# Context columns of the dense stages put on the split high/low products, with the weights split in place

## The chip, the cores and the metric

The kernel runs on one core of one Trainium2 chip. The metric is the device time of one execution in microseconds (us). Five engines matter by name: PE (TensorE, matrix products), PEld (the weight loads of TensorE, shown as a row of their own), DVE (VectorE), ACT (ScalarE) and SP (SyncE, which issues the weight transfers). A stage's matmuls write PSUM tiles named `bank`; everything else named below lies in SBUF.

## The reference

One step of a two-layer backbone over 640 tokens of width 1024: 512 latent tokens (`x_sample`) and 128 context tokens (`x_prompt`). Layer 0 mixes with mLSTM and RWKV-7 heads, layer 1 with a Mamba-2 scan. What matters here are the dense products, all in float32:

```python
proj = h @ w_in                                   # layer 0: 1024 -> 3856 columns
out  = jnp.concatenate([ya, yb], -1) @ w_out      # layer 0: 1024 -> 1024
gate, up = jnp.split(h @ ffn_w_in, 2, axis=-1)    # both layers: 1024 -> 2 x 2816
y = (jax.nn.silu(gate) * up) @ ffn_w_out          # both layers: 2816 -> 1024
out = y @ od_w_out                                # layer 1: 2048 -> 1024
```

Context and latent tokens share all weights. The kernel keeps activations transposed, with features on the 128 partitions and the 640 tokens along the free axis: columns `LAT` (0 to 511) are latent, columns `CTX` (512 to 639) are context.

## The kernel before

The program is a list of stages. Every engine runs its part of a stage and then a fence (`L196` and around), so a stage starts when all three compute engines have left the one before. Weights come in *units*: one unit is a slab of up to 1024 x 128 weights, 512 KB, that SP fetches into one of the four slots of `ring` (`fetch`, L220) when the unit that last used the slot is done (`unit_done`). A unit has `kt` slices (8 or 6) of 128 x 128 weights; each slice is the stationary operand of a few products that accumulate in a `bank` pair, 512 latent columns in one bank and 128 context columns in the next.

There are two ways to compute a unit.

- `unit` (L222 to L232) uses plain float32: per slice one product with 512 columns (L230) and one with 128 (L231). The trace shows each float32 product as two MATMUL records with a weight load each.
- `unit_split` (L238 to L254) takes the 512 latent columns in three products of the type float32r, which the trace shows as one record each. Weights and activations are both split into a high part (a copy into float32r) and a low part (the original minus the high part), and the products high·high, high·low and low·high are summed (L250, L251, L252). The 128 context columns stay on one plain float32 product (L253).

The splitting is done by ACT and DVE. For the weights of a unit, ACT writes the high part (`high_of`, L257) and DVE the low part (`low_of`, L260), both into `w_split`, which has two slots in most stages and four in `stage_ffn_in`; ACT waits until the unit that last used a slot is done. For the activations, at a stage's start, ACT copies each 128-row tile (`high_of_rhs`, L265) and DVE subtracts (`low_of_rhs`, L270), 512 columns at a time; PE's first product waits for all low tiles and for the first unit's low weights.

The dense stages, with units and slices:

| stage | way | units x slices |
|---|---|---|
| `stage_even_in` (layer 0 input) | 28 units split, last 4 plain | 28 x 8, 4 x 8 |
| `stage_out` (layer 0 output) | plain | 8 x 8 |
| `stage_ffn_in` (twice) | split | 44 x 8 each |
| `stage_out_wide` as FFN output (twice) | split | 8 x (8 + 8 + 6) each |
| `stage_out_wide` as layer 1 output | split | 8 x 16 |

That makes 928 split slices with the *narrow* tiles (`h_split`: `stage_even_in` and `stage_ffn_in`), 480 with the *wide* ones (`wide_high`, `wide_low`), and 96 plain slices (32 + 64). The input products of the Mamba layer (`stage_ssd`, L1733 and L1734) are plain too and lie outside the change.

In the output stages the loop over outputs has two or four turns. DVE walks through a turn in order: low weights of unit n, then the residual sum of a finished output two units back (L1393). The first low weights of the next turn stand behind the last residual sum of this one.

Of the kernel before, what the change touches and what calls it, by code (L numbers as in the profile page):

```python
# [17 lines left out]
ALU = mybir.AluOpType  # L18
ACT = mybir.ActivationFunctionType
AX_X = mybir.AxisListType.X  # L20
F32 = mybir.dt.float32

# [90 lines left out]
def _build(ctx, nc, a, outs):  # L113
# [20 lines left out]
    x = sb("x", [P, KD, T])  # L134
    ring = sb("ring", [P, 4, KD, P])
# [8 lines left out]
    NSPLIT = 4 * 2 * KD * P + 2 * KD * LATN  # L144
    with nc.sbuf_tensor("below_splits", [P, NAR - NSPLIT], F32):
        with nc.sbuf_tensor("w_split", [P, 4, 2, KD, P], mybir.dt.float32r) as w_split, \
                nc.sbuf_tensor("h_split", [P, 2, KD, LATN], mybir.dt.float32r) as h_split:
            pass

    def over_arena(name, at, shape):  # L150

        with nc.sbuf_tensor(f"{name}_below", [P, at], F32):
            with nc.sbuf_tensor(name, shape, mybir.dt.float32r) as t:
                return t


    wide_at = NAR - NSPLIT + 2 * 2 * KD * P
    wide_high_t = [over_arena(f"wide_high{k}", wide_at + k * LATN, [P, LATN]) for k in range(KF)]
    wide_low_t = [over_arena(f"wide_low{k}", KD * T + k * T, [P, LATN]) for k in range(KF)]
# [74 lines left out]

    narrow_high, narrow_low = (lambda k: h_split[:, 0, k, :]), (lambda k: h_split[:, 1, k, :])
    wide_high, wide_low = (lambda k: wide_high_t[k][:, :]), (lambda k: wide_low_t[k][:, :])

    def unit_split(s, ws, pr, high, low, rhs, v, low_done, first=True, last=True):  # L238

        pe = eng_of["pe"]
        pe.wait_ge(*low_done)
        if first:
            pe.wait_ge(psum_free[pr], v + 1)
        kt = rhs.shape[1]
        for k in range(kt):
            st, en = first and k == 0, last and k == kt - 1
            o = pair[pr][:, LAT]
# [4 lines left out]
        mm.then_inc(unit_done, 1)  # L254
# [4 lines left out]
    def low_of(s, ws, kt=KD):  # L259
        return V.tensor_tensor(w_split[:, ws, 1, 0:kt], ring[:, s, 0:kt], w_split[:, ws, 0, 0:kt].bitcast(F32),  # L260
                               ALU.subtract)
# [206 lines left out]
    def stage_even_in(h, qk, vo, pb, gates):  # L468
        assert top[0] <= NAR - NSPLIT + 2 * 2 * KD * P
# [7 lines left out]
        NSP = 4 + 3  # L477
# [12 lines left out]
        def pe(pe):  # L490
            q, v = u0 // 4, v0 // 2
            pe.wait_ge(hl_s, KD)
            with pe.Fori(0, NSP) as i:
                for s in range(4):
                    unit_split(s, 2 + s % 2, s % 2, narrow_high, narrow_low, h, i * 2 + (v + s // 2), (wl_s, i * 4 + (s + 1)))
            q, v = q + NSP, v + 2 * NSP
            for s, (_, m) in enumerate(last):
                unit(s, q, s % 2, v + s // 2, h, KD, m)

        def act(act):  # L500
            q = u0 // 4

            def high(t, s):
# [5 lines left out]
            def ahead(t, s):  # L509

                high(t + (s + 2) // 4, (s + 2) % 4)
# [19 lines left out]
            for s in range(4):  # L531
                evac(0, q, s, 8 + s, pb, True)
                if s < 2:
                    ahead(q - u0 // 4, s)
            q += 1
            for s, t in ((0, 12), (1, 13)):
                evac(0, q, s, t, pb, True)
            unit_wait(act, q, 2)
# [5 lines left out]
        def dve(dve):  # L544
# [6 lines left out]
            with dve.Fori(0, NSP) as i:  # L551
                for s in range(4):
                    dve.wait_ge(wh_s, i * 4 + (s + 1))
                    low_of(s, 2 + s % 2).then_inc(wl_s, 1)
# [741 lines left out]
    def stage_out(rhs, w, split, gate_at):  # L1296

        per = {1: 4, 2: 2, 3: 4}[len(split)]
        nu = per * len(split)
        u0, v0 = unit0[0], out0[0]  # L1300
        unit0[0] += 8 * len(split)
        out0[0] += 8
        wv = w.rearrange("(k p) n -> p k n", p=P)
        k0 = [sum(split[:n]) for n in range(len(split))]

        def fetches(sp):
            with sp.Fori(0, 8 // per) as i:
                for n in range(nu):
                    o, m = n // len(split), n % len(split)
                    fetch(sp, n % 4, i * (nu // 4) + (u0 // 4 + n // 4),  # L1310
                          wv[:, k0[m]:k0[m] + split[m], bass.ds(i * (per * P) + o * P, P)], split[m], P)

        def pe(pe):
            with pe.Fori(0, 8 // per) as i:
                for n in range(nu):
                    o, m = n // len(split), n % len(split)
                    unit(n % 4, i * (nu // 4) + (u0 // 4 + n // 4), o % 2, i * (per // 2) + (v0 // 2 + o // 2),
                         rhs[:, k0[m]:k0[m] + split[m], :], split[m], P, m == 0, m == len(split) - 1)

        def dve(dve):  # L1320
            with turns(dve, 8 // per, []) as i:
                for o in range(per):
                    n = o * len(split) + len(split) - 1
                    unit_wait(dve, i * (nu // 4) + (u0 // 4 + n // 4), n % 4)
                    for s, c in ((1, LAT), (0, CTX)):
                        xt = x[:, bass.ds(i * per + o, 1), c].rearrange("p o t -> p (o t)")
                        g = mod[:, bass.ds(i * per + (gate_at + o), 1), s:s + 1].rearrange("p o t -> p (o t)")
                        ins = V.scalar_tensor_tensor(xt, pair[o % 2][:, c], g, xt, ALU.mult, ALU.add)
                    ins.then_inc(psum_free[o % 2], 1)

        return pe, (lambda act: None), dve, fetches


# [4 lines left out]
    def stage_out_wide(rhs, w, split, gate_at):  # L1338

        per = {2: 2, 3: 4}[len(split)]  # L1340
# [19 lines left out]
        def pe(pe):  # L1360
            pe.wait_ge(rl_s, r0 + sum(split))
            with pe.Fori(0, nt) as i:
                for n in range(nu):
                    o, m = n // len(split), n % len(split)
                    ks = slice(k0[m], k0[m] + split[m])
                    unit_split(n % 4, n % 2, o % 2, lambda k, k1=k0[m]: wide_high(k1 + k), lambda k, k1=k0[m]: wide_low(k1 + k), rhs[:, ks],
# [3 lines left out]
        def act(act):  # L1370
            high_of_rhs(rhs, wide_high, rh_s)
            with turns(act, nt, []) as i:
                for n in range(nu):
                    act.wait_ge(w_ready[n % 4], q_of(i, n) * 16 + 16)
                    act.wait_ge(unit_done, i * nu + (u0 + 4 + n - 1))
                    high_of(n % 4, n % 2, split[n % len(split)]).then_inc(wh_s, 1)

        def dve(dve):
            low_of_rhs(dve, rhs, wide_high, wide_low, rh_s, rl_s, r0)
            with turns(dve, nt, []) as i:  # L1380
                for n in range(nu + 2):
                    if n < nu:
                        dve.wait_ge(wh_s, i * nu + (w0 + n + 1))
                        low_of(n % 4, n % 2, split[n % len(split)]).then_inc(wl_s, 1)
# [13 lines left out]
    def stage_ffn_in(h, hid, w, name):  # L1398

        assert top[0] + 2 * T <= NAR - NSPLIT  # L1400
# [15 lines left out]
        def pe(pe):  # L1416
            pe.wait_ge(hl_s, KD)
            with pe.Fori(0, turns_n) as i:
                for s in range(4):
                    unit_split(s, s, s % 2, narrow_high, narrow_low, h, i * 2 + (v0 // 2 + s // 2), (wl_s, i * 4 + (s + 1)))  # L1420
# [7 lines left out]
        def act(act):  # L1428
            def high(i, s):
                act.wait_ge(w_ready[s], i * 16 + (u0 // 4 * 16 + 16))  # L1430
                act.wait_ge(unit_done, i * 4 + (u0 + s + 1))
                high_of(s, s).then_inc(wh_s, 1)
# [16 lines left out]
        def dve(dve):  # L1449
            def low(i, s):  # L1450
                dve.wait_ge(wh_s, i * 4 + (s + 1))
                low_of(s, s).then_inc(wl_s, 1)
# [499 lines left out]
    region(lambda: stage_out(cat, a["ev_w_out"][0], (8,), 16))  # L1952

    def ffn(l):
# [4 lines left out]
               lambda: stage_out_wide(hid, a["ffn_w_out"][l], (8, 8, 6), 48 * l + 40))  # L1959
# [11 lines left out]
           lambda: stage_out_wide(yc, a["od_w_out"][0], (8, 8), 48 + 16))  # L1971
# [108 lines left out]
```

## Time and profile before

| | |
|---|---|
| median of 3 runs | 3572.94 us (3570.38 to 3575.9) |
| profiled execution, span | 3571.6 us |
| PE busy | 3069.0 us (86%) |
| PEld busy | 2459.5 us (69%) |
| DVE busy | 1515.4 us (42%) |
| ACT busy | 728.8 us (20%) |
| mean granted TensorE clock | 0.867 of 2.4 GHz |

The span is 1.3 us below the median of the runs. Matmuls are pipelined and their ends are modelled, so the duration in a MATMUL row is longer than the time to the next product; what a product costs in a stream is read from the distance of starts, or from a count of records in a stretch. A clock of 1.00 means 2.4 GHz and 0.50 means 1.2 GHz, the only two levels in this trace.

### The profile page before, as it was taken

How to read it: one execution, taken by the hardware profiler on the slowest of the kernel's cores; microseconds unless marked ns; L12 is line 12 of the kernel's file. 1: busy time of each engine (PE TensorE's matmuls, PEld its weight loads, DVE VectorE, ACT ScalarE, POOL GpSimd, SP SyncE). 2: the span in 40 equal slices, each digit the busy share in tenths (PEclk: the TensorE clock that was granted, in tenths of full speed). 3: DMA queues.
4: the chain of work that ended last, by engine and by line, in shares of the span. 5: the costliest groups of instructions: out<-in, count | busy, mean ns of one | idle time of the engine just before them, and what ended most of it. 6: DMA issues, size and time to landing. Idle time of an engine off the chain costs nothing.

```text
span 3571.6 us, 49794 instructions
## 1 busy us (share of the span) xinstructions
PE 3069.0 (86%) x20104; PEld 2459.5 (69%) x20104; DVE 1515.4 (42%) x2905; ACT 728.8 (20%) x1161; POOL 0.2 (0%) x4
## 2 busy tenths in 40 slices
PE   7799869883999998799989688888887497999897
PEld 6687769763889985588868445555554285888686
DVE  1310655557666562322232336666666513222323
ACT  0321200020111100322221213333333313222211
POOL 0000000000000000000000000000000000000000
PEclk6899556655999977899999889999998698999998
DMA  5122412221000012122212122222222021222121
GB/s 165 41 71 57 118 48 77 75 60 32 5 2 2 2 43 80 42 70 70 70 55 71 37 55 71 72 71 77 73 71 73 7 60 40 71 70 70 56 68 53
DMA packets 404830, 210.10 MB, mean 59 GB/s; under 512 B 13368, under 2 KB 402886, under 8 KB 404550
## 3 DMA queue, kind: packets, MB, share of 16 engines
q1 hardware_dynamic: 345344, 173.36, 16.9%
q10 hardware_dynamic: 59334, 34.66, 3.2%
q8 instruction: 102, 1.67, 0.2%
q14 instruction: 50, 0.41, 0.0%
HBM read 202.32 MB, written 5.67 MB: 58 GB/s over the span
## 4 chain that ended last, share of the span: by engine, by line
PE 73%; DVE 18%; ACT 3%; issue 3%; DVEq 1%; ACTq 1%; DMA 1%
PE bank L250 10%; PE bank L251 9%; PE bank L252 9%; PE bank L253 9%; PE bank L1733 7%; PE bank L377 3%; PE bank L1055 3%; PE bank L230 2%; PE bank L1734 2%; PE bank L443 2%; PE bank L1777 2%; PE bank L1774 2%; PE bank L1107 1%; PE bank L1113 1%; DVE wide_low L270 1%
## 5 line engine op out<-in xcount | busy, mean ns | idle before, releaser
L253 PEld LDWEIGHTS bank<-arena,ring 128*128 128x128 f32 x2816 | 537.3, 191 | 129.0
L253 PE MATMUL bank<-arena,ring 128*128 128x128 f32 x2816 | 545.1, 276 | 0.0
L250 PE MATMUL bank<-h_split,w_split 128*128 128x512 f32 x928 | 450.1, 485 | 65.7 <-DVE w_split L260 65.7
L260 DVE TENSOR_TENSOR w_split<-ring,w_split 128x1024 fp32r<-128x1024 f32 x180 | 214.9, 1201 | 561.3 <-ACT w_split L257 552.4
L1733 PE MATMUL bank<-arena,ring 128*128 128x512 f32 x768 | 410.6, 617 | 2.1 <-ACTq L196 2.1
L251 PE MATMUL bank<-h_split,w_split 128*128 128x512 f32 x928 | 370.2, 399 | 0.0
L252 PE MATMUL bank<-h_split,w_split 128*128 128x512 f32 x928 | 369.3, 398 | 0.0
L257 ACT ACTIVATE w_split<-ring 128x1024 fp32r<-128x1024 f32 x180 | 186.1, 1040 | 729.0 <-PE bank L253 378.4
L250 PE MATMUL bank<-wide_high,w_split 128*128 128x512 f32 x480 | 234.1, 488 | 76.6 <-DVE w_split L260 76.6
L377 PEld LDWEIGHTS bank<-cs_T,ring 128*128 128x128 f32 x1536 | 292.9, 297 | 2.6 <-issue 1.4
L377 PE MATMUL bank<-cs_T,ring 128*128 128x2 f32 x1536 | 288.9, 323 | 2.1 <-ACTq L196 2.1
L1734 PEld LDWEIGHTS bank<-arena,ring 128*128 128x128 f32 x768 | 150.7, 196 | 194.3 <-issue 194.3
L250 PEld LDWEIGHTS bank<-h_split,w_split 128*128 128x128 f32 x928 | 179.4, 193 | 66.3 <-issue 66.3
L1459 DVE TENSOR_TENSOR arena<-arena,bank 128x640 f32 (+1 forms) x44 | 36.1, 821 | 411.3 <-PE bank L253 411.3
L252 PEld LDWEIGHTS bank<-h_split,w_split 128*128 128x128 f32 x928 | 174.7, 188 | 45.0
L1055 PE MATMUL bank<-arena 64*64 64x64 f32 x3520 | 186.5, 224 | 9.1 <-DVE arena L1193 7.1
L252 PE MATMUL bank<-wide_high,w_split 128*128 128x512 f32 x480 | 194.3, 405 | 0.0
L251 PE MATMUL bank<-wide_low,w_split 128*128 128x512 f32 x480 | 191.9, 400 | 0.0
L1055 PEld LDWEIGHTS bank<-arena 64*64 64x64 f32 x3520 | 170.4, 134 | 22.7 <-DVE arena L1193 12.7
L251 PEld LDWEIGHTS bank<-h_split,w_split 128*128 128x128 f32 x928 | 179.6, 194 | 0.0
L1774 PE MATMUL bank<-arena 128*64 128x128 f32 x640 | 74.2, 313 | 96.8 <-DVE arena L1823 96.3
L1734 PE MATMUL bank<-arena,ring 128*128 128x128 f32 x768 | 150.4, 278 | 0.0
(351 smaller groups left out, 4245.2 us busy)
## 6 DMA issues: line engine op xcount, KB each, us to landing
ring<-in_mod_w_dram SPq DMA_DIRECT2D x96, 512.0 KB, 3.7
ring<-in_ffn_w_in_dram SPq DMA_DIRECT2D x88, 512.0 KB, 3.6
ring<-in_od_w_in_dram SPq DMA_DIRECT2D x48, 512.0 KB, 3.8
arena<-cumulative_decays ACTq DMA_DIRECT2D x80, 256.0 KB, 3.5
ring<-in_ffn_w_out_dram SPq DMA_DIRECT2D x32, 512.0 KB, 3.8
ring<-in_ev_w_in_dram SPq DMA_DIRECT2D x30, 512.0 KB, 3.5
ring<-in_od_w_out_dram SPq DMA_DIRECT2D x16, 512.0 KB, 3.8
ring<-in_ffn_w_out_dram SPq DMA_DIRECT2D x16, 384.0 KB, 3.3
```

The costliest lines, as they stand in the source:

```text
L230: E.matmul(pair[pr][0:m, 0:LATN], ring[:, s, k, 0:m], rhs[:, k, LAT], start=st, stop=en)
L250: E.matmul(o, w_split[:, ws, 0, k, :], high(k), start=st, stop=False)
L251: E.matmul(o, w_split[:, ws, 0, k, :], low(k), start=False, stop=False)
L252: E.matmul(o, w_split[:, ws, 1, k, :], high(k), start=False, stop=en)
L253: mm = E.matmul(pair[pr][:, CTX], ring[:, s, k, :], rhs[:, k, CTX], start=st, stop=en)
L257: return A.activation(w_split[:, ws, 0, 0:kt], ring[:, s, 0:kt], ACT.Copy)
L260: return V.tensor_tensor(w_split[:, ws, 1, 0:kt], ring[:, s, 0:kt], w_split[:, ws, 0, 0:kt].bitcast(F32), ALU.subtract)
L377: mm = E.matmul(out, ring[:, s, k, :], cs_T[:, k, :], start=(k == 0), stop=(k == KD - 1))
L1055: mm = E.matmul(out[h, j, :], lhs[h, j, :], rhs[h, j, :], start=True, stop=True)
L1733: E.matmul(pair[pr][:, 0:LATN], ring[:, s, k, :], h[:, k, LAT], start=st, stop=en)
L1734: mm = E.matmul(pair[pr][:, LATN:T], ring[:, s, k, :], h[:, k, CTX], start=st, stop=en)
L1774: E.matmul(o, dx[k % 2][:, hh, :], ee[k % 2][:, hh, :], start=True, stop=n < 2)
```

## The change

Every dense product goes through `unit_split`, and `unit` is gone. Per slice the three float32r products are now issued for both column ranges, latent and context in turn, so six products stand where four stood (three of 512 columns and one plain product of 128). The high weights have four slots (`w_high`), and the low weights are written over the fetched weights themselves (`ring_low` is the same memory as `ring`), so ACT no longer waits for `unit_done` before it writes high weights. The activation tiles are split over all 640 columns; the low tiles are written over the activations. `stage_out` and `stage_out_wide` become one function, so the layer 0 output is split as well, and so are the last four units of `stage_even_in`.

```diff
-    def unit(s, q, pr, v, rhs, kt, m=P, first=True, last=True):
+    def unit_split(s, pr, high, low, kt, v, low_done, first=True, last=True):
         pe = eng_of["pe"]
-        pe.wait_ge(w_ready[s], q * 16 + 16)
+        pe.wait_ge(*low_done)
         if first:
             pe.wait_ge(psum_free[pr], v + 1)
         for k in range(kt):
             st, en = first and k == 0, last and k == kt - 1
-            E.matmul(pair[pr][0:m, 0:LATN], ring[:, s, k, 0:m], rhs[:, k, LAT], start=st, stop=en)
-            mm = E.matmul(pair[pr][0:m, LATN:T], ring[:, s, k, 0:m], rhs[:, k, CTX], start=st, stop=en)
+            for w, x_, s1, s2 in ((w_high, high(k), st, False), (w_high, low(k), False, False),
+                                  (ring_low, high(k), False, en)):
+                for c in (LAT, CTX):
+                    mm = E.matmul(pair[pr][:, c], w[:, s, k, :], x_[:, c], start=s1, stop=s2)
         mm.then_inc(unit_done, 1)
...
-            E.matmul(o, w_split[:, ws, 0, k, :], high(k), start=st, stop=False)
-            E.matmul(o, w_split[:, ws, 0, k, :], low(k), start=False, stop=False)
-            E.matmul(o, w_split[:, ws, 1, k, :], high(k), start=False, stop=en)
-            mm = E.matmul(pair[pr][:, CTX], ring[:, s, k, :], rhs[:, k, CTX], start=st, stop=en)
...
-    def high_of(s, ws, kt=KD):
-        return A.activation(w_split[:, ws, 0, 0:kt], ring[:, s, 0:kt], ACT.Copy)
+    def high_of(s, kt=KD, m=P):
+        return A.activation(w_high[:, s, 0:kt, 0:m], ring[:, s, 0:kt, 0:m], ACT.Copy)
...
-            A.activation(high(k), rhs[:, k, LAT], ACT.Copy).then_inc(high_s, 1)
+            A.activation(high(k), rhs[:, k, :], ACT.Copy).then_inc(high_s, 1)
...
-            V.tensor_tensor(low(k), rhs[:, k, LAT], high(k).bitcast(F32),
+            V.tensor_tensor(low(k), rhs[:, k, :], high(k).bitcast(F32),
...
-                act.wait_ge(unit_done, t * 4 + (u0 + 4 + s - 1))
-                high_of(s, 2 + s % 2).then_inc(wh_s, 1)
+                high_of(s, KD, m).then_inc(wh_s, 1)
...
-    region(lambda: stage_out(cat, a["ev_w_out"][0], (8,), 16))
+    region(lambda: stage_out(cat, narrow_high, narrow_low, a["ev_w_out"][0], (8,), 16))
```

On PE, the first slice of `stage_even_in` reads before as follows (L493 opens the loop over turns, L245 is the wait for the unit's low weights; `h_split` holds both parts of the activations, and `arena`,`ring` are the unsplit ones):

```order
L493 UNCONDITIONAL_BRANCH
L493 ISA
L245 ISA
L250 MATMUL bank<-h_split,w_split 128x512
L251 MATMUL bank<-h_split,w_split 128x512
L252 MATMUL bank<-h_split,w_split 128x512
L253 MATMUL bank<-arena,ring 128x128
```

and in the changed kernel (L234 is the same wait, and all products come from L240):

```order
L234 ISA
L240 MATMUL bank<-h_high,w_high 128x512
L240 MATMUL bank<-h_high,w_high 128x128
L240 MATMUL bank<-h_low,w_high 128x512
L240 MATMUL bank<-h_low,w_high 128x128
L240 MATMUL bank<-h_high,ring_low 128x512
L240 MATMUL bank<-h_high,ring_low 128x128
```

The one plain 128-column product at the end of the slice has become three 128-column products, one behind each 512-column product and with the same weights as that one.

On DVE, the layer 0 output stage stands before directly behind the fence of the stage that ends with L382 (L99 opens the loop over turns, and L1328 is the residual sum of an output):

```order
L382 TENSOR_TENSOR mod<-bank,vec 128x16 [waits dve_chain,unit_done]
L99 UNCONDITIONAL_BRANCH [waits dve_chain,dve_stage_end,act_stage_end,pe_stage_end]
L99 ISA
L1328 ISA [waits unit_done]
L1328 ISA
L1328 SCALAR_TENSOR_TENSOR x<-bank,mod,x 128x512
```

and in the changed kernel (L369 is the old L382, L257 makes the low activations, L247 the low weights, and L1339 is the residual sum):

```order
L369 TENSOR_TENSOR mod<-bank,vec 128x16 [waits dve_chain,unit_done]
L257 TENSOR_TENSOR h_low<-arena,h_high 128x640 [waits dve_chain,dve_stage_end,wide_rhs_high,act_stage_end,pe_stage_end]
L257 TENSOR_TENSOR h_low<-arena,h_high 128x640 [waits wide_rhs_high] x7
L100 UNCONDITIONAL_BRANCH
L100 ISA
L247 TENSOR_TENSOR ring_low<-ring,w_high 128x1024 [waits wide_w_high]
```

Eight activation tiles and the first unit's weights are now split between the fence and the stage's first product; before, that product waited for no work of DVE.

## Rows read from the trace of the kernel before

**Rows 1.** The page's first line.
```profile
span 3571.6 us, 49794 instructions
```

**Rows 2.** The page's chain that ended last, by engine: shares of the span.
```profile
PE 73%; DVE 18%; ACT 3%; issue 3%; DVEq 1%; ACTq 1%; DMA 1%
```

**Rows 3.** Windows, line L251 alone: us, busy and records of PE, PEld; clock; DMA.
```profile
1500.00:1800.00 300.00, 128.42 (x324) 62.21 (x324) 1.00 0.24 71
```

**Rows 4.** Groups by shape: records, busy us, mean ns, idle before and its releaser.
```profile
L253 PE MATMUL bank<-arena,ring 128*128 128x128 f32 x2816 | 545.1, 276 | 0.0
...
L250 PE MATMUL bank<-h_split,w_split 128*128 128x512 f32 x928 | 450.1, 485 | 65.7 <-DVE w_split L260 65.7
...
L250 PE MATMUL bank<-wide_high,w_split 128*128 128x512 f32 x480 | 234.1, 488 | 76.6 <-DVE w_split L260 76.6
...
L251 PEld LDWEIGHTS bank<-h_split,w_split 128*128 128x128 f32 x928 | 179.6, 194 | 0.0
L250 PEld LDWEIGHTS bank<-h_split,w_split 128*128 128x128 f32 x928 | 179.4, 193 | 66.3 <-issue 66.3
...
L257 ACT ACTIVATE w_split<-ring 128x1024 fp32r<-128x1024 f32 x164 | 172.6, 1058 | 608.9 <-DMA ring<-in_ffn_w_in_dram 350.5 <-PE bank L253 258.4
```

**Rows 5.** Timeline of PE in the first `stage_ffn_in`: start us, us, what.
```profile
1600.45 0.28 PE L253 MATMUL bank<-arena,ring 128*128 128x128 f32 x1
1600.48 0.48 PE L250 MATMUL bank<-h_split,w_split 128*128 128x512 f32 x1
1600.80 0.40 PE L251 MATMUL bank<-h_split,w_split 128*128 128x512 f32 x1
1601.04 0.40 PE L252 MATMUL bank<-h_split,w_split 128*128 128x512 f32 x1
1601.27 0.38 PE L253 MATMUL bank<-arena,ring 128*128 128x128 f32 x2
```

**Rows 6.** Timeline of the weight loads in the same slice.
```profile
1600.45 0.19 PEld L250 LDWEIGHTS bank<-h_split,w_split 128*128 128x128 f32 x1
1600.56 0.19 PEld L251 LDWEIGHTS bank<-h_split,w_split 128*128 128x128 f32 x1
```

**Rows 7.** Timeline of PE in the layer 1 output stage: one line, two slices.
```profile
2880.82 0.39 PE L251 MATMUL bank<-wide_low,w_split 128*128 128x512 f32 x1
...
2881.74 0.39 PE L251 MATMUL bank<-wide_low,w_split 128*128 128x512 f32 x1
```

**Rows 8.** Timeline at a turn of that stage, loads then product, idle in brackets.
```profile
2886.98 0.19 PEld L250 LDWEIGHTS bank<-wide_high,w_split 128*128 128x128 f32 x1 [2.75 <-issue]
2887.09 0.19 PEld L251 LDWEIGHTS bank<-wide_low,w_split 128*128 128x128 f32 x1
...
2886.99 0.49 PE L250 MATMUL bank<-wide_high,w_split 128*128 128x512 f32 x1 [2.57 <-DVE w_split L260]
```

**Rows 9.** Timeline of plain loads whose products have two columns.
```profile
1379.35 2.98 PEld L377 LDWEIGHTS bank<-cs_T,ring 128*128 128x128 f32 x26
```

**Rows 10.** Timeline of PE in the plain output stage: two starts, three slices apart.
```profile
1389.80 1.02 PE L230 MATMUL bank<-arena,ring 128*128 128x512 f32 x2
...
1393.05 1.02 PE L230 MATMUL bank<-arena,ring 128*128 128x512 f32 x2
```

**Rows 11.** Timeline at stage starts: layer 0 output, then first `stage_ffn_in`.
```profile
1383.46 2.07 PE L230 MATMUL bank<-arena,ring 128*128 128x512 f32 x2 [0.71 <-ACTq L196]
...
1481.92 4.27 ACT L265 ACTIVATE h_split<-arena 128x512 fp32r<-128x512 f32 x8 [0.18 <-ACTq L196]
...
1488.76 0.79 PE L250 MATMUL bank<-h_split,w_split 128*128 128x512 f32 x1 [21.59 <-DVE w_split L260]
```

**Rows 12.** Groups by shape: two-operand DVE work on 512 and on 640 columns.
```profile
L270 DVE TENSOR_TENSOR wide_low<-arena,wide_high 128x512 fp32r<-128x512 f32 x60 | 36.4, 687 | 3.0 <-ACT wide_high L265 3.0
...
L1459 DVE TENSOR_TENSOR arena<-arena,bank 128x640 f32 x40 | 32.9, 821 | 365.7 <-PE bank L253 365.7
```

**Rows 13.** Windows, the stretch behind a turn: busy of each engine, clock 0.50, DMA.
```profile
2888.20:2891.20 3.00, 3.00 (x10) 2.42 (x10) 0.00 (x0) 0.00 (x0) 0.00 (x0) 0.50 0.00 0
```

More of the change, by code:

```diff
@@ L21 @@
 F32 = mybir.dt.float32
+F32R = mybir.dt.float32r
 P = 128
@@ L134, in _build @@
     x = sb("x", [P, KD, T])
+    with nc.sbuf_tensor("ring_low", [P, 4, KD, P], F32R) as ring_low:
+        pass
     ring = sb("ring", [P, 4, KD, P])
@@ L141, in _build @@
     NAR = 39000
[L144 to L148, printed above, removed]
-    def over_arena(name, at, shape):
[L152 to L159, printed above, removed]
+    def over_arena(name, at, shape):
+        with ExitStack() as below:
+            if at:
+                below.enter_context(nc.sbuf_tensor(f"{name}_below", [P, at], F32))
+            return below.enter_context(nc.sbuf_tensor(name, shape, F32R))
+    W_HIGH_AT = NAR - 4 * KD * P
+    H_HIGH_AT = W_HIGH_AT - KD * T
+    WIDE_HIGH_AT = W_HIGH_AT - KF * T
+    w_high = over_arena("w_high", W_HIGH_AT, [P, 4, KD, P])
+    h_high = over_arena("h_high", H_HIGH_AT, [P, KD, T])
+    h_low = over_arena("h_low", 0, [P, KD, T])
+    wide_high_t = [over_arena(f"wide_high{k}", WIDE_HIGH_AT + k * T, [P, T]) for k in range(KF)]
+    wide_low_t = [over_arena(f"wide_low{k}", KD * T + k * T, [P, T]) for k in range(KF)]
     arena = sb("arena", [P, NAR])
@@ L229, in unit, with low_of @@
             st, en = first and k == 0, last and k == kt - 1
-            E.matmul(pair[pr][0:m, 0:LATN], ring[:, s, k, 0:m], rhs[:, k, LAT], start=st, stop=en)
-            mm = E.matmul(pair[pr][0:m, LATN:T], ring[:, s, k, 0:m], rhs[:, k, CTX], start=st, stop=en)
+            for w, x_, s1, s2 in ((w_high, high(k), st, False), (w_high, low(k), False, False),
+                                  (ring_low, high(k), False, en)):
+                for c in (LAT, CTX):
+                    mm = E.matmul(pair[pr][:, c], w[:, s, k, :], x_[:, c], start=s1, stop=s2)
         mm.then_inc(unit_done, 1)
[L235 to L249, printed above, removed]
-            E.matmul(o, w_split[:, ws, 0, k, :], high(k), start=st, stop=False)
-            E.matmul(o, w_split[:, ws, 0, k, :], low(k), start=False, stop=False)
-            E.matmul(o, w_split[:, ws, 1, k, :], high(k), start=False, stop=en)
-            mm = E.matmul(pair[pr][:, CTX], ring[:, s, k, :], rhs[:, k, CTX], start=st, stop=en)
-        mm.then_inc(unit_done, 1)
-    def high_of(s, ws, kt=KD):
-        return A.activation(w_split[:, ws, 0, 0:kt], ring[:, s, 0:kt], ACT.Copy)
-    def low_of(s, ws, kt=KD):
-        return V.tensor_tensor(w_split[:, ws, 1, 0:kt], ring[:, s, 0:kt], w_split[:, ws, 0, 0:kt].bitcast(F32),
+    def high_of(s, kt=KD, m=P):
+        return A.activation(w_high[:, s, 0:kt, 0:m], ring[:, s, 0:kt, 0:m], ACT.Copy)
+    def low_of(s, kt=KD, m=P):
+        return V.tensor_tensor(ring_low[:, s, 0:kt, 0:m], ring[:, s, 0:kt, 0:m], w_high[:, s, 0:kt, 0:m].bitcast(F32),
                                ALU.subtract)
@@ L468, in stage_even_in @@
     def stage_even_in(h, qk, vo, pb, gates):
-        assert top[0] <= NAR - NSPLIT + 2 * 2 * KD * P
+        assert top[0] <= H_HIGH_AT
         hh_s, hl_s = sem("ei_h_high"), sem("ei_h_low")
@@ L476, in stage_even_in @@
         loops = ((4, 0), (3, 4 * AH * P + 16))
-        NSP = 4 + 3
+        NSP = 4 + 3 + 1
         last = ((3600, P), (3792, P), (3728, 64), (2048, 16))
@@ L490, in pe @@
         def pe(pe):
-            q, v = u0 // 4, v0 // 2
+            v = v0 // 2
             pe.wait_ge(hl_s, KD)
@@ L494, in pe, with high, ahead @@
                 for s in range(4):
[L495 to L498, printed above, removed]
+                    unit_split(s, s % 2, narrow_high, narrow_low, KD, i * 2 + (v + s // 2), (wl_s, i * 4 + (s + 1)))
         def act(act):
             q = u0 // 4
-            def high(t, s):
+            def high(t, s, m=P):
                 act.wait_ge(w_ready[s], t * 16 + (u0 // 4 * 16 + 16))
-                act.wait_ge(unit_done, t * 4 + (u0 + 4 + s - 1))
-                high_of(s, 2 + s % 2).then_inc(wh_s, 1)
-            def ahead(t, s):
-                high(t + (s + 2) // 4, (s + 2) % 4)
+                high_of(s, KD, m).then_inc(wh_s, 1)
+            def ahead(t, s, m=P):
+                high(t + (s + 2) // 4, (s + 2) % 4, m)
             high_of_rhs(h, narrow_high, hh_s)
@@ L532, in act @@
                 evac(0, q, s, 8 + s, pb, True)
-                if s < 2:
-                    ahead(q - u0 // 4, s)
+                ahead(q - u0 // 4, s)
             q += 1
@@ L537, in act @@
                 evac(0, q, s, t, pb, True)
+                ahead(q - u0 // 4, s, last[s + 2][1])
             unit_wait(act, q, 2)
@@ L550, in dve @@
             low_of_rhs(dve, h, narrow_high, narrow_low, hh_s, hl_s)
-            with dve.Fori(0, NSP) as i:
+            with dve.Fori(0, NSP - 1) as i:
                 for s in range(4):
                     dve.wait_ge(wh_s, i * 4 + (s + 1))
-                    low_of(s, 2 + s % 2).then_inc(wl_s, 1)
+                    low_of(s).then_inc(wl_s, 1)
+            for s, (_, m) in enumerate(last):
+                dve.wait_ge(wh_s, 4 * (NSP - 1) + s + 1)
+                low_of(s, KD, m).then_inc(wl_s, 1)
         return pe, act, dve, fetches
@@ L1293, in stage_rwkv_out @@
         return pe, act, dve, fetches
[L1296 to L1331, printed above, removed]
     rh_s, rl_s = sem("wide_rhs_high"), sem("wide_rhs_low")
@@ L1336, in _build, with stage_out @@
     wide_rhs, wide_w = [0], [0]
-    def stage_out_wide(rhs, w, split, gate_at):
-        per = {2: 2, 3: 4}[len(split)]
+    def stage_out(rhs, high, low, w, split, gate_at):
+        per = {1: 4, 2: 2, 3: 4}[len(split)]
         nu = per * len(split)
@@ L1364, in pe @@
                     o, m = n // len(split), n % len(split)
-                    ks = slice(k0[m], k0[m] + split[m])
-                    unit_split(n % 4, n % 2, o % 2, lambda k, k1=k0[m]: wide_high(k1 + k), lambda k, k1=k0[m]: wide_low(k1 + k), rhs[:, ks],
+                    unit_split(n % 4, o % 2, lambda k, k1=k0[m]: high(k1 + k), lambda k, k1=k0[m]: low(k1 + k), split[m],
                                i * (per // 2) + (v0 // 2 + o // 2), (wl_s, i * nu + (w0 + n + 1)),
@@ L1370, in act @@
         def act(act):
-            high_of_rhs(rhs, wide_high, rh_s)
+            high_of_rhs(rhs, high, rh_s)
             with turns(act, nt, []) as i:
@@ L1374, in act @@
                     act.wait_ge(w_ready[n % 4], q_of(i, n) * 16 + 16)
-                    act.wait_ge(unit_done, i * nu + (u0 + 4 + n - 1))
-                    high_of(n % 4, n % 2, split[n % len(split)]).then_inc(wh_s, 1)
+                    high_of(n % 4, split[n % len(split)]).then_inc(wh_s, 1)
         def dve(dve):
-            low_of_rhs(dve, rhs, wide_high, wide_low, rh_s, rl_s, r0)
+            low_of_rhs(dve, rhs, high, low, rh_s, rl_s, r0)
             with turns(dve, nt, []) as i:
@@ L1398, in stage_ffn_in @@
     def stage_ffn_in(h, hid, w, name):
-        assert top[0] + 2 * T <= NAR - NSPLIT
+        assert top[0] + 2 * T <= H_HIGH_AT
         gs = take(2, T)
@@ L1430, in high @@
                 act.wait_ge(w_ready[s], i * 16 + (u0 // 4 * 16 + 16))
-                act.wait_ge(unit_done, i * 4 + (u0 + s + 1))
-                high_of(s, s).then_inc(wh_s, 1)
+                high_of(s).then_inc(wh_s, 1)
             def turn(i, more):
@@ L1451, in low @@
                 dve.wait_ge(wh_s, i * 4 + (s + 1))
-                low_of(s, s).then_inc(wl_s, 1)
+                low_of(s).then_inc(wl_s, 1)
             def turn(i, more):
```

10 lines of the change are left out of this document (6 added, 4 removed).

## The prediction

> **What bounds the kernel now.** I read the chain of waits first, by engine: PE holds 73% of the span of 3571.6 us [rows 1, 2]. So the question is what a dense slice costs on PE. A window inside the first FFN input stage, filtered to one line of the slice, answers it: 324 records of L251 in 300 us at clock 1.00 [rows 3], one slice every 0.926 us. In the layer 1 output stage the same line comes back after 0.92 us [rows 7]. The groups by shape give the number of slices: 928 narrow and 480 wide [rows 4].
>
> Then the timeline of one slice, taken apart by starts [rows 5]. From L251 to L252 pass 0.24 us, from L252 to L253 0.23: that is what one float32r product of 512 columns costs in a stream. L253 is two records in 0.38 us with a mean of 0.276 each [rows 4, 5], so they start 0.10 to 0.11 apart. From the second of them (1600.45) to L251 (1600.80) pass 0.35 us, though only one product, L250, lies between. The loads explain it [rows 6]: the weights of L250 begin to load at 1600.45, when the second L253 record begins, and the next load begins at 1600.56. The products say the same: L251 starts at 1600.80, so L250 cannot have streamed before about 1600.56. A load thus begins only when the product before it has taken up its own weights, and it needs 0.11 us. Behind a product of 512 columns (0.24) it is hidden. Behind a short one it is not: 0.35 is 0.11 of load and 0.24 of stream. The slice is 0.35 + 0.24 + 0.23 + 0.11 = 0.93, as counted.
>
> Is 0.11 the load, or the second plain record, which streams about as long? Two places separate them. Where plain products have only two columns, 26 loads stand in 2.98 us [rows 9]; less the last one's own 0.19, that is 2.79 / 25 = 0.11 each. And behind an idle PE, with no product in front, two float32r loads also start 0.11 apart (2886.98, 2887.09) [rows 8]. So float32r weights load no faster than plain ones.
>
> **The change, part by part.**
>
> *The slice.* The plain context product goes (two records, two loads); three float32r products of 128 columns come, with a load each. That the new context product uses the same weights as the one before it saves nothing: L250 and L251 share their weights today, and each has 928 loads [rows 4]. A context product's load hides behind the 512-column product ahead of it. Its own successor's load does not hide: each 128-column product costs one load time, 0.11, whatever its columns take below that. A pair costs 0.11 + 0.24 = 0.35, the distance that stands in the trace now, and the slice has three pairs: 1.05 us. Narrow: 928 x (1.05 - 0.927) = +114 us. Wide: 480 x (1.05 - 0.92) = +62 us. A 128-column float32r product is nowhere in the trace. From below its stream is a quarter of 0.233, 0.058; from above it is what two plain records take, 2 x 0.108 = 0.217. I take "at most 0.11", since one record of 512 costs what 512 columns at 2.4 GHz would (0.213) plus 0.02, and one record of 128 by that scale is half a load. Both ends return below as rivals.
>
> *The plain slices.* Three of them take 3.25 us in the layer 0 output [rows 10], 1.083 each. With 1.05 instead, 96 slices (64 there, 32 at the end of the layer 0 input) give back 96 x 0.033 = -3 us.
>
> *Splitting 640 columns instead of 512.* It stands before the first product of its stage, with PE idle. DVE is the slower of the pair. Its work on 512 columns takes 0.687 and on 640 columns 0.821 [rows 12]: +0.134 a tile. Tiles: 3 x 8 narrow, 2 x 22 and 16 wide, 84 in all: +11 us.
>
> *The layer 0 output.* Its first product came 0.71 us behind the fence [rows 11]. It now waits for eight tiles and the first unit's weights. In the FFN input, which has just this prelude, the first product comes 6.84 us behind ACT's first copy (1481.92 to 1488.76) [rows 11]; with 8 x 0.134 more that is 7.9, so about +7.6 against today. Its loop has two turns, and behind DVE's wait for the last output of a turn stand the residual sum and then the next turn's low weights, for which PE waits: 2.57 us where the trace has such a turn [rows 8]. Behind such an idle PE the clock is at 0.50 for 3 us [rows 13], half of which is lost; the old start ran cold too, so I count +1 in all. Together +11 us.
>
> *Edits at nothing.* Four slots for the high weights take away ACT's wait for PE: 258 us of idle time before its weight copies [rows 4]. PE covers that: in the 300 us of rows 3 no wait of PE is left to remove, and the copies take 1.06 us a unit against 8 slices of 0.93. If the cover were gone, each unit would cost at most that copy. What stays late at a turn is DVE's order, which is unchanged. Low weights written over `ring` move no transfer, since the slot was freed by `unit_done` and still is; the units get longer, so transfers have more time. ACT's larger copies at a stage's start run ahead of DVE's.
>
> *Sum.* 114 + 62 - 3 + 11 + 11 = +195 us, against the profiled span of 3571.6; that span lies 1.3 us under the median of the runs shown, so 3572.9 + 195 = 3768, and I say 3769 with the roundings carried along.
>
> **A rule that speaks for the other sign.** The trace has float32r loads at 0.19 us a record like plain ones [rows 4, 6] and 0.11 apart [rows 8, 9]. The Trainium skill's "TensorE: Matmul & The Clock Gate", section "Weight-path perf modes — Fast Weight Load (FWL) and DoubleRow", has loads of 128 weights in a type other than FP32 go by a fast path, measured at about twice the speed; if float32r counts as such a type, a context step would be about 0.06 by estimate and the kernel faster, as in the second rival. No row here shows such a load.
>
> **The rivals.**
>
> *A narrow float32r product is slow in itself.* It passes its columns four times, as two plain records of 128 do. For it: nothing in the trace, but no row excludes it. A context step is 0.217, the slice 3 x (0.217 + 0.233) = 1.35: 928 x 0.423 + 480 x 0.43 + 96 x 0.267 + 22 = +647 us, 4220.
>
> *Faster: the load between a context product and the next latent one is hidden* (a quick load, or one that starts while the 512-column product ahead still streams). Place: the three context products of each slice. The step is then 0.058, the slice 3 x (0.233 + 0.058) = 0.873: 928 x -0.054 + 480 x -0.047 + 96 x -0.21 + 22 = -71 us, about 3500. It decides from a step under 0.07: all slices together break even at 0.92, which is 0.307 a pair. Against it: rows 8 and 9, where nothing stands in the way of a quicker load.
>
> *Only part of the load is exposed.* Some of the 0.11 is start-up, which a steady stream might overlap. With a step of 0.08 the slice is 0.96: 928 x 0.033 + 480 x 0.04 + 96 x -0.123 + 22 = +60 us, 3633. The 0.11 of rows 6 and 9, both in a steady stream, speaks against it. The Trainium skill, same page, section "Back-to-back issue gap", gives 81 ns for a load with a 128-column product and 131 ns with a 512-column one; this trace has 0.23 to 0.24 for the latter, so the rule does not carry over to float32r as it stands.
>
> **How the numbers follow.** Forecast 0.80, slow narrow product 0.08, hidden load 0.08, partly exposed load 0.04. The forecast's own range: a pair of 0.337 (0.11 and a stream of 0.227, the least distance that the rounding of rows 5 allows) makes the slice 1.01 and the sum +135, 3708; a pair of 0.363, with a stream that bears 0.012 more for each change of bank, makes it 1.09 and the sum +255, 3828. I widen the lower end to 3695, since the start-up of the load is the least sure number. Range 3695 to 3830; left out are the slow narrow product and the two cases below. A measurement of this kernel can tell a change of about 0.2%, 7 us. Slower: 0.80 + 0.08 + 0.04 less 0.01 that a part-hidden load lands at break-even = 0.91. Faster 0.08, same 0.01.
>
> **What the profile after would show.** Right: the weight load records in dense stretches are equal in number to six a slice; the 512-column product starts its next neighbour 0.35 us after the context product before it; 286 slices in 300 us instead of 324; clock 1.00 inside those stretches; the layer 0 output's first product some 8 us behind its fence, with one wait of about 2.6 us in the middle. Wrong: fewer loads than products; context products 0.22 apart from their successor's stream; a clock of 0.50 inside the dense stretches, for which the trace gives no sign; or PE waiting for DVE's low weights between units.

## The result, and the profile after

The changed kernel takes 3722.86 us (median of 4 runs, 3719.69 to 3729.29) against 3574.42 us before (4 runs): 1.0418 times as long, 95% interval 1.0403 to 1.0432. The forecast was 3769, range 3695 to 3830. Sign and mechanism came out as forecast; the increase is 148 us where 195 was expected.

The page of the changed kernel begins with the span, 155.7 us longer than that of [rows 1]; its chain by engine reads nearly as in [rows 2].

```profile
span 3727.3 us, 52883 instructions
...
PE 74%; DVE 18%; issue 3%; ACT 3%; DVEq 1%; ACTq 1%; DMA 1%
```

The window that answers to [rows 3], in the first FFN input stage and filtered to the line of the six products (us, then busy time and records of PE and PEld, clock, DMA share, GB/s):

```profile
1530.00:1830.00 300.00, 300.00 (x1755) 262.67 (x1755) 1.00 0.22 65
```

1755 records are 292.5 slices of six: 1.026 us a slice (1.027 by the distance of starts), where there were 324 slices at 0.926. The clock is 1.00 in both, so the difference is not the clock's.

The groups by shape that answer to [rows 4] show the counts: 1024 narrow slices (928 and the 96 that were plain), with one product of 512 and one of 128 columns for each pair of parts, and a weight load for each of the two, though their weights are the same.

```profile
L240 PEld LDWEIGHTS bank<-h_low,w_high 128*128 128x128 f32 x2048 | 309.5, 191 | 45.3
...
L240 PE MATMUL bank<-h_low,w_high 128*128 128x512 f32 x1024 | 455.8, 445 | 0.0
...
L240 PE MATMUL bank<-h_low,w_high 128*128 128x128 f32 x1024 | 228.4, 223 | 0.0
```

The timelines of one slice, which answer to [rows 5, 6]. Each PE row is a 512-column product with the 128-column product behind it; each PEld row is the load for the next 512-column product, which begins with the short product, and the load after it.

```profile
1700.20 0.51 PE L240 MATMUL bank<-h_high,ring_low 128*128 128x512 f32 x2
1700.55 0.51 PE L240 MATMUL bank<-h_high,w_high 128*128 128x512 f32 x2
1700.89 0.50 PE L240 MATMUL bank<-h_low,w_high 128*128 128x512 f32 x2
```

```profile
1700.49 0.30 PEld L240 LDWEIGHTS bank<-h_high,w_high 128*128 128x128 f32 x2
1700.83 0.30 PEld L240 LDWEIGHTS bank<-h_low,w_high 128*128 128x128 f32 x2
```

A pair comes every 0.34 us. Of the 0.30 of a load row the last 0.19 is one load's own duration, so the two loads of a row start 0.11 apart: the first begins with the context product (1700.49) and only when it is through does the latent stream begin and let the next one start. The latent product's row begins at 1700.55, 0.06 behind the context product. I read this as its issue, and what follows as a wait for its weights: these 512-column products last 445 ns on the mean, where L251 has 0.40 in [rows 5].

The layer 0 output [rows 11] now waits for DVE at its start and once more at its turn. Behind these two rows stands the sum of PE's waits for low weights, first in the changed kernel and then in the one before (us in total, times, longest):

```profile
1412.24 0.90 PE L240 MATMUL bank<-h_high,w_high 128*128 128x512 f32 x2 [8.50 <-DVE ring_low L247]
...
1450.84 0.55 PE L240 MATMUL bank<-h_high,w_high 128*128 128x512 f32 x2 [2.55 <-DVE ring_low L247]
```

```profile
PE bank L240 <- DVE ring_low L247: 165.1, 13, 33.0
```

```profile
PE bank L250 <- DVE w_split L260: 142.3, 11, 30.8
```

Two waits more, 22.8 us more. The account of the 155.7 us of span: 1408 slices that were split and now take 1.027 (928 x 0.100 + 480 x 0.107 = +144), 96 that were plain at 1.083 (-5), PE's waits for DVE +23 less the 0.7 that the layer 0 output waited before. That is +161, 5 more than measured. The seven dense stretches by themselves, from the first product to the last, are 141 us longer, as the account has it; what lies between them, less the waits, is 5 us shorter, though the change does not touch it (from the last dense product to the end pass 36.2 us instead of 38.4).

### The profile page after: what moved, and what is told of

It reads as the page before. It is cut to its first block, busy times and chain, and to the rows that moved or that the text cites. A ratio compares the mean times of both kernels' runs of the same rounds, so it can differ in the third digit from the quotient of the medians.

```text
span 3727.3 us, 52883 instructions
## 1 busy us (share of the span) xinstructions
PE 3201.7 (86%) x21704; PEld 2644.0 (71%) x21704; DVE 1544.5 (41%) x2925; ACT 752.2 (20%) x1181; POOL 0.2 (0%) x4
## 4 chain that ended last, share of the span: by engine, by line
PE 74%; DVE 18%; issue 3%; ACT 3%; DVEq 1%; ACTq 1%; DMA 1%
PE bank L240 42%; PE bank L1678 7%; PE bank L364 3%; PE bank L1041 3%; PE bank L1679 2%; PE bank L430 1%; PE bank L1722 1%; PE bank L1719 1%; PE bank L1093 1%; PE bank L1099 1%; DVE wide_low L257 1%; DVE arena L897 1%; DVE arena L820 1%; ACT arena L423 1%; DVE arena L1202 1%
## 5 line engine op out<-in xcount | busy, mean ns | idle before, releaser
L240 PE MATMUL bank<-h_high,w_high 128*128 128x512 f32 (+1 forms) x2048 | 521.9, 336 | 80.2 <-DVE ring_low L247 80.2
L240 PE MATMUL bank<-h_high,ring_low 128*128 128x512 f32 (+1 forms) x2048 | 520.3, 335 | 0.0
L240 PE MATMUL bank<-h_low,w_high 128*128 128x512 f32 (+1 forms) x2048 | 517.7, 334 | 0.0
L247 DVE TENSOR_TENSOR ring_low<-ring,w_high 128x1024 fp32r<-128x1024 f32 (+1 forms) x192 | 226.6, 1194 | 446.0 <-ACT w_high L244 437.2
L240 PEld LDWEIGHTS bank<-h_high,w_high 128*128 128x128 f32 x2048 | 309.4, 191 | 125.9 <-issue 81.1
L240 PEld LDWEIGHTS bank<-h_low,w_high 128*128 128x128 f32 x2048 | 309.5, 191 | 45.3
L240 PEld LDWEIGHTS bank<-h_high,ring_low 128*128 128x128 f32 x2048 | 309.2, 191 | 42.1
L240 PE MATMUL bank<-wide_high,w_high 128*128 128x512 f32 x960 | 248.2, 340 | 84.9 <-DVE ring_low L247 84.9
L1679 PEld LDWEIGHTS bank<-arena,ring 128*128 128x128 f32 x768 | 150.3, 196 | 193.3 <-issue 193.3
L240 PE MATMUL bank<-wide_high,ring_low 128*128 128x512 f32 x960 | 246.8, 338 | 0.0
L240 PE MATMUL bank<-wide_low,w_high 128*128 128x512 f32 x960 | 246.2, 338 | 0.0
L240 PEld LDWEIGHTS bank<-wide_high,w_high 128*128 128x128 f32 x960 | 147.3, 194 | 108.1 <-issue 86.9
L1339 DVE SCALAR_TENSOR_TENSOR x<-bank,mod,x 128x512 f32 x64 | 32.3, 547 | 360.8 <-PE bank L240 360.8
L240 PEld LDWEIGHTS bank<-wide_low,w_high 128*128 128x128 f32 x960 | 147.7, 194 | 21.7
L240 PEld LDWEIGHTS bank<-wide_high,ring_low 128*128 128x128 f32 x960 | 147.2, 194 | 20.3
```

The lines of the kernel that those rows point to most:

```text
L240: mm = E.matmul(pair[pr][:, c], w[:, s, k, :], x_[:, c], start=s1, stop=s2)
L247: return V.tensor_tensor(ring_low[:, s, 0:kt, 0:m], ring[:, s, 0:kt, 0:m], w_high[:, s, 0:kt, 0:m].bitcast(F32), ALU.subtract)
L1679: mm = E.matmul(pair[pr][:, LATN:T], ring[:, s, k, :], h[:, k, CTX], start=st, stop=en)
```

## The experiments

e5 and e6 were executed once each, the others four times, beside seven executions of the kernel before on the same chip. The window shown of each is one of 300 us at clock 1.00 inside the first FFN input stage, filtered to the line of the products, so that one number, the records, gives the slice.

**Half of the context columns (e1_ctx64).**

```diff
-                for c in (LAT, CTX):
+                for c in (LAT, slice(LATN, LATN + 64)):
```

> The changed kernel, with the context products cut from 128 to 64 columns; half of the context columns of every dense stage are left out. Theory (the load of the next weights is what a short product costs): the distance from a context product to its successor's stream stays 0.11 us, the slice 1.02 to 1.03, the time that of the changed kernel, 3723 within 15. Rival A (the narrow product costs by its columns, 0.45 ns each): the slice falls by 3 x 0.029, 1504 slices give -131 us, about 3592. Rival B (each product has a fixed price of about 0.07 beside 0.32 ns a column, which also gives 0.11 for 128 columns and 0.23 for 512): the slice falls by 3 x 0.020, -92 us, about 3631.

```profile
1535.00:1835.00 300.00, 300.00 (x1743) 260.70 (x1743) 1.00 0.21 63
```

1743 / 6 = 290.5 slices, 1.033 us: halving the columns of three products in six saved nothing. Both rivals that let a short product cost by its columns (0.94 or 0.97) fall. In the second FFN input stage the count is that of the changed kernel, and why the first has 0.7% fewer is not known:

```profile
3160.00:3460.00 300.00, 300.00 (x1755) 262.43 (x1754) 1.00 0.22 64
```

The whole kernel even became slower, 3748.43 us, ratio to before 1.0489 (1.0466 to 1.0511), outside the 15 us that were expected around 3723. Most of that is the clock. The first 8 us of products of the first FFN output stage, here and in the changed kernel (busy time of the engines, then the clock):

```profile
1912.90:1920.90 8.00, 7.86 (x25) 6.71 (x26) 3.15 (x4) 0.00 (x0) 0.00 (x0) 0.50 0.00 0
```

```profile
1902.90:1910.90 8.00, 7.92 (x36) 6.83 (x37) 3.08 (x3) 0.00 (x0) 0.00 (x0) 0.76 0.00 0
```

Behind the same idle stretch (19.53 us) the clock stayed at 1.2 GHz for the whole 8 us here; in the changed kernel it rose within them. Over the seven dense stretches the clock stood at 1.2 GHz for 84 us here and for 47 in the changed kernel, longer in six of the seven, and the stretches are 20 us longer of the 27 between the two profiled spans. At that level a pair takes about 0.63 us (25 records in 7.86 us) instead of 0.34, so 37 us more of it cost about 17, by estimate. Why the clock rose later is not shown. What the half that is not computed does to stages further on was not followed.

**The same products, grouped (e2_grouped).**

```diff
-            for w, x_, s1, s2 in ((w_high, high(k), st, False), (w_high, low(k), False, False),
-                                  (ring_low, high(k), False, en)):
-                for c in (LAT, CTX):
+            for c in (LAT, CTX):
+                for w, x_, s1, s2 in ((w_high, high(k), st, False), (w_high, low(k), False, False),
+                                      (ring_low, high(k), False, en)):
```

> The changed kernel, with the six products of a slice in another order: the three of 512 latent columns first, then the three of 128 context columns. The same work and the same loads, but one change of bank in a slice and back instead of six changes. Theory (exposed loads): three loads of a slice still stand behind a 128-column product, two of them ahead of another such product, so the slice stays 3 x 0.23 + 3 x 0.11 = 1.02 and the time 3723 within 15. Rival (the price lies in going from one bank to the other and back, or from a long product to a short one): the slice falls to about 3 x 0.23 + 3 x 0.06 + two changes of 0.05 = 0.97 or less, -80 us or more.

```profile
1530.00:1830.00 300.00, 300.00 (x1754) 262.29 (x1754) 1.00 0.22 65
```

292.3 slices, as in the changed kernel to one record. The time is 3732.05 us, within the 15 us expected, and the ratio to before 1.0453 (1.0434 to 1.0471), just above the interval of the changed kernel (1.0403 to 1.0432). The two profiled spans differ by 3 us, and the dense stretches by less than 1 us. So the changes of bank and the alternation of long and short cost nothing that shows in the slice; the 9 us between the medians have no explanation here. Three loads stand behind a short product in either order.

**Another cut: 448 and 192 columns (e3_cut448), 320 and 320 (e4_cut320).** The two products of a pair cover the same 640 columns, cut elsewhere; the second part goes to the next bank from its first column on, and the evacuations of the dense stages read the pieces accordingly.

```diff
+    PARTS = ((slice(0, CUT), slice(0, CUT)), (slice(CUT, T), slice(512, 512 + T - CUT)))
...
-                for c in (LAT, CTX):
-                    mm = E.matmul(pair[pr][:, c], w[:, s, k, :], x_[:, c], start=s1, stop=s2)
+                for c, o in PARTS:
+                    mm = E.matmul(pair[pr][:, o], w[:, s, k, :], x_[:, c], start=s1, stop=s2)
...
-                    A.activation(gs[:, m, :], pair[0][:, 0:T], ACT.Silu).then_inc(psum_free[0], 1)
+                    for t, o in PARTS:
+                        ins = A.activation(gs[:, m, t], pair[0][:, o], ACT.Silu)
+                    ins.then_inc(psum_free[0], 1)
```

> The changed kernel, with the 640 columns of every product cut at 448 instead of 512: products of 448 and 192 columns. Theory (a product costs its stream, 0.45 ns a column, but never less than the load of 0.11): 0.203 + 0.109 = 0.312 a pair, 0.94 a slice, 1504 slices x -0.09 = -135 us, about 3588. Rival B (a fixed price and 0.32 ns a column): the pair does not depend on the cut, 0.341, no change, 3723. Pure streaming without a floor would give 0.29 a pair, 0.87 a slice, 3490, but the changed kernel already excludes that at 128 columns.

> The changed kernel, with the 640 columns cut into two products of 320. Theory: a stream of 320 x 0.45 = 0.145 is longer than the load of 0.11, no load is exposed, the pair is 0.29, the slice 0.87 to 0.89, 1504 x -0.145 = -218 us, about 3505: below the changed kernel by 6% and below the kernel before (3574) by 2%. Rival B (a fixed price for every product): the pair stays at 0.341, no change, 3723.

The windows, 448 first:

```profile
1510.00:1810.00 300.00, 300.00 (x1912) 285.81 (x1911) 1.00 0.23 69
```

```profile
1480.00:1780.00 300.00, 300.00 (x2056) 300.00 (x2055) 1.00 0.25 74
```

318.7 slices of 0.941 and 342.7 slices of 0.875, where the theory gave 0.94 and 0.87 to 0.89 and the rival no change from 1.026. With 320 columns the pairs come every 0.29 us:

```profile
1700.03 0.46 PE L251 MATMUL bank<-h_low,w_high 128*128 128x320 f32 x2
1700.32 0.46 PE L251 MATMUL bank<-h_high,ring_low 128*128 128x320 f32 x2
1700.61 0.46 PE L251 MATMUL bank<-h_high,w_high 128*128 128x320 f32 x2
```

Each product takes half of that, 0.146, longer than a load (0.11), and nothing is exposed. The kernel takes 3519.82 us, ratio to before 0.9859 (0.9842 to 0.9875): the same three-product arithmetic for all 640 columns is 1.4% faster than the kernel before, and 5.5% faster than the changed kernel. For 448 it is 3627.2 us, ratio 1.016 (1.0143 to 1.0177). The slices came as forecast, the times did not quite: 3588 and 3505 were expected. Both lie above what their measured slices alone would give from 3723 (1504 slices x -0.085 = 3595, and x -0.151 = 3496), by 32 and 24 us. The traces show where: with 320 columns the seven dense stretches are 225 us shorter than in the changed kernel, as 1504 x 0.151 = 227 has it, so the extra evacuation pieces of ACT and DVE cost almost nothing there; with 448 columns they are 119 us shorter, where 128 were due. Between the first FFN output and the layer 1 output, where the code of the Mamba layer is unchanged, pass 861 us instead of 851, and with 448 columns 859. Why that stretch got longer stays open.

**Whose load it is (e5_lat_w64, e6_ctx_w64).** Only 64 of the 128 weight columns in the products of one range: the latent one as below in e5, `CTX` in place of `LAT` in e6.

```diff
-                    mm = E.matmul(pair[pr][:, c], w[:, s, k, :], x_[:, c], start=s1, stop=s2)
+                    m = P // 2 if c is LAT else P
+                    mm = E.matmul(pair[pr][0:m, c], w[:, s, k, 0:m], x_[:, c], start=s1, stop=s2)
```

> The changed kernel, with only 64 of the 128 weight columns in the products of 512 latent columns; half of the latent outputs of every dense stage are left out. Theory (a short product waits for the load of the next weights): the exposed load is the one for the latent product, and with half the columns it takes about half of 0.11, so the context step falls to the stream of its 128 columns, about 0.06, the pair from 0.341 to about 0.29, the slice from 1.027 to 0.87 or 0.89. Rival (a 128-column product occupies the engine for 0.11 whatever is loaded behind it): the slice stays at 1.027. The time itself may differ by what the stale half does to the clock; the slice is read inside the long stretches.

> The counterpart: only 64 of the 128 weight columns in the products of 128 context columns; half of the context outputs are left out. Theory: this halves the load that is already hidden behind the 512-column product, so the slice stays at 1.027. Rival (the price belongs to the context product itself, its own load and its own columns): the slice falls towards 0.9.

The one execution of each took 3497.25 and 3734.41 us. The windows, first with the latent loads halved, then with the context loads halved:

```profile
1480.00:1780.00 300.00, 300.00 (x2063) 254.41 (x2062) 1.00 0.25 75
```

```profile
1535.00:1835.00 300.00, 300.00 (x1755) 215.81 (x1754) 1.00 0.22 65
```

343.8 slices of 0.873 and 292.5 slices of 1.026. The columns that stream are the same 640 in all three kernels. Halving the load that stands behind the short product takes 0.051 off each pair, and halving the load in front of it, which is hidden behind 512 columns, takes off nothing. The 0.291 of e5's pair is also what the same 640 columns take as 320 + 320 (0.292), where no load is exposed. The short product of e5 keeps its 128 columns and its full weights, and it no longer takes 0.11: that excludes a least time of the short product itself, the one rival that the cuts had left. The loads of e5, the latent one (64 wide) first in each row: 0.25 us from the first one's start to the second one's end, where the changed kernel has 0.30:

```profile
1700.21 0.25 PEld L241 LDWEIGHTS bank<-h_high,w_high 128*64 128x64 f32 x2
1700.50 0.25 PEld L241 LDWEIGHTS bank<-h_low,w_high 128*64 128x64 f32 x2
```

**The plain products last (e7_plain_last).** The kernel before, with the plain context products of a unit behind its 24 float32r products.

```diff
             E.matmul(o, w_split[:, ws, 1, k, :], high(k), start=False, stop=en)
+        for k in range(kt):
+            st, en = first and k == 0, last and k == kt - 1
             mm = E.matmul(pair[pr][:, CTX], ring[:, s, k, :], rhs[:, k, CTX], start=st, stop=en)
```

> The kernel before, with the eight plain context products of a unit moved behind its 24 float32r products; the same work. It tests why the pair cost 0.341 in the changed kernel where 0.35 stood in the trace of before. Theory (going from a plain record to a float32r product costs about 0.01 more than a load and a stream): the slice falls from 0.927 to 3 x 0.231 + 2 x 0.109 = 0.911, in the wide stages from 0.920 to the same, -19 us, -0.5%. Rival (the 0.01 belongs to each product behind a short one): plain records follow plain ones without it already, and the slice stays between 0.92 and 0.927, no change beyond 0.2%.

One line of the slice, as in [rows 3], and the start and the end of a unit in the timeline of PE (L255 is the old L253):

```profile
1500.00:1800.00 300.00, 128.47 (x331) 62.15 (x330) 1.00 0.25 73
```

```profile
1600.67 0.48 PE L250 MATMUL bank<-h_split,w_split 128*128 128x512 f32 x1
...
1606.25 1.95 PE L255 MATMUL bank<-arena,ring 128*128 128x128 f32 x16
1607.95 0.48 PE L250 MATMUL bank<-h_split,w_split 128*128 128x512 f32 x1
1608.27 0.39 PE L251 MATMUL bank<-h_split,w_split 128*128 128x512 f32 x1
```

The count of 331 takes in more than its share, since the eight L251 of a unit now stand close together, so the slice is read from starts. The L250 behind the plain records starts 0.03 after the last of them, as in [rows 5]; fifteen steps from one plain record to the next thus take 1.67 us, 0.111 each. From the unit's first L250 at 1600.67 to the next unit's at 1607.95 pass 7.28 us, 0.910 a slice, as the theory said for the narrow stages. For the wide stages it said 0.911 too, and there it failed. A unit of eight slices in the first FFN output stage, from its first L250 to that of the next unit, takes 7.34 us, 0.918 a slice, where the kernel before has 0.92 [rows 7]:

```profile
1864.44 0.48 PE L250 MATMUL bank<-wide_high,w_split 128*128 128x512 f32 x1
...
1871.78 0.48 PE L250 MATMUL bank<-wide_high,w_split 128*128 128x512 f32 x1
```

The time is 3557.22 us, ratio to before 0.9958 (0.9941 to 0.9975): 15 us less, where 19 were expected. The 928 narrow slices alone, at 0.017 each, give 16.

So the same regrouping saves 0.017 us a slice in the narrow stages and at most 0.002 in the wide ones, and a fixed price for the change of type does not explain it. The step from the last plain record (1607.92) to L251 (1608.27) is still 0.35 in e7, once in a unit instead of eight times. Against a load and a stream (0.11 and 0.23) it carries some 0.01; seven of them fewer make 0.07 of the 0.13 us by which a narrow unit got shorter. The rest is that its float32r products now stand 0.227 apart, twelve of them in 2.72 us, where [rows 5] have 0.23 to 0.24; the plain records, at 0.111 instead of 0.108, give a part of that back.

```profile
1602.84 0.39 PE L250 MATMUL bank<-h_split,w_split 128*128 128x512 f32 x1
...
1605.56 0.39 PE L250 MATMUL bank<-h_split,w_split 128*128 128x512 f32 x1
```

What makes the narrow stages differ from the wide ones was not tried.

## Why the prediction was right, point by point

*The slice.* The mechanism held in every part: each product has its load though the weights repeat, a load starts with the product before it and takes 0.11, behind 128 columns it is exposed, and the clock stays at 1.00. The size was off: the step that put a pair at "0.35, the distance that stands in the trace now" measured 0.342. That distance was taken from a plain record to the second float32r product behind it, and it is 0.35 in e7 too, where the plain records stand apart; between the float32r products of the changed kernel the same step, one load and one stream, is 0.342. So the figure was carried over from a place that the changed kernel does not have. Why that place costs 0.01 more is not shown. Counted over three pairs it is 0.023 to 0.024 a slice, and over 1504 slices 35 us of the 47 that the forecast was too high. 292.5 slices stand in 300 us where 286 were forecast. The lower bound of the range, 0.337 a pair from the rounding of [rows 5], was nearer to what came.

*The narrow float32r product.* "At most 0.11" was right: its columns take less than the load that follows, and e5, with that load shortened, has the pair at 0.291, which leaves 0.06 for 128 columns beside 0.23 for 512. The rival of four passes (4220 us) is out.

*The plain slices* gave back 5 us instead of 3, as worked out from the same smaller pair.

*Splitting 640 columns and the layer 0 output.* 11 us were expected of each. The six starts that waited for DVE before wait 11.8 us longer in all. The layer 0 output starts 8.50 us late instead of 0.71, +7.8 against the +7.6 worked out from the FFN input's prelude, and waits 2.55 us at its turn, where 2.57 were expected: +10.3.

*Edits at nothing.* ACT's freed wait moved nothing: inside the dense stretches PE is busy all of 300 us in both kernels, and no wait for low weights appears between units. The waits are 13 where there were 11: the start of the layer 0 output and its turn.

*The rivals.* A quicker weight load did not come: the load of 128 float32r weights is 0.11 in the changed kernel too, as in [rows 8]. The partly hidden load is out by the pair of 0.342, which is the whole 0.11 and a stream of 0.23.

The rest of the 47, some 12 us, falls in part to the plain slices (2) and to the stretches between the dense stages, which are 5 us shorter; the remainder lies within the spread of the runs (10 us), in which the profiled execution stands 6 us above the median.

## What to carry to other kernels

In all these runs a product costs the longer of its own stream and the load of the next product's weights, so look for the short product in a stream and ask what loads behind it; adding up columns misses it. When a width has to be cut in two, cut it so that neither part streams for less than a load takes: the same 640 columns cost 1.026 us a slice as 512 + 128, 0.941 as 448 + 192 and 0.875 as 320 + 320. And take a distance from a place where only the kind of instruction that stays is present: 0.35, read where a float32r product follows a plain one, was 0.342 where all are float32r.

## What the runs showed of the hardware that was not expected

- Plain and float32r products in turn cost 0.017 us a slice more than the same products grouped by type in the narrow stages (0.927 against 0.910), but at most 0.002 in the wide ones (0.920 against 0.918). The grouping of float32r products by bank saved nothing (1755 and 1754 records in 300 us).
- Leaving out half of the context columns made the kernel 26 us slower than the changed one: the records in the long stretches are within 1%, but behind the idle stretch before the first FFN output the clock stayed at 1.2 GHz for the whole of 8 us, where the changed kernel had 0.76 on the mean, and over the dense stretches it stood there for 84 us instead of 47. This is one profiled execution of each, and the cause is not shown.
